# Attention values of a hybrid encoder layer: one float32 matmul in place of three split passes, V staged whole

**Profile.** How to read it: one execution, slowest core, us unless ns; L and a number is a source line. 1 busy time by engine, 2 the same in 40 slices (tenths; PEclk the granted TensorE clock), 3 DMA queues, 4 the chain that set the end, 5 groups by cost and what they waited for, 6 DMA issues and landing times.

```text
span 800.7 us, 12804 instructions; the slowest of 8 cores (784.0 to 800.7 us)
## 1 busy us (share of the span) xinstructions
PE 722.6 (90%) x5230; PEld 699.9 (87%) x5230; DVE 498.0 (62%) x919; ACT 290.0 (36%) x475; POOL 103.2 (13%) x105
## 2 busy tenths in 40 slices
PE   1889999999999999999777898979699999999992
PEld 1889999999999999989677787859599999999992
DVE  5678566666767752675765876685655555554335
ACT  2244141514333333243443444533533333332210
POOL 0000000000000000101543444460000000000003
PEclk9989999999999999999697898869788898889997
DMA  8841222222313014257976764833236444544401
GB/s 230 225 147 60 82 94 89 67 87 76 126 43 130 20 60 122 82 151 177 200 45 138 162 136 110 234 142 115 97 129 239 159 159 163 183 180 159 158 1 54
DMA packets 59289, 100.70 MB, mean 126 GB/s; under 512 B 9616, under 2 KB 46680, under 8 KB 53344
## 3 DMA queue, kind: packets, MB, share of 16 engines
q1 hardware_dynamic: 57280, 92.82, 40.1%
q10 hardware_dynamic: 1952, 7.08, 2.8%
HBM read 80.74 MB, written 17.18 MB: 122 GB/s over the span
## 4 chain that ended last, share of the span: by engine, by line
PE 77%; DVE 8%; SPq 4%; DMA 4%; issue 3%; ACT 3%; POOL 1%; DVEq 0%; POOLq 0%; ACTq 0%
PE psum L793 21%; PE psum L795 20%; PE psum L794 20%; DMA kB<-c_lo_rows 2%; PE psum L874 2%; PE psum L788 2%; SPq L518 1%; POOL p_lo L757 1%; PE psum L939 1%; SPq L586 1%; PE psum L940 1%; PE psum L961 1%; PE psum L963 1%; PE psum L838 1%; PE psum L857 1%
## 5 line engine op out<-in xcount | busy, mean ns | idle before, releaser
L1868 DVE TENSOR_TENSOR s_lo<-s_raw,s_hi 128x2048 fp32r<-128x2048 f32 x37 | 86.7, 2343 | 85.4 <-ACT s_hi L1406 85.2
L1406 ACT ACTIVATE s_hi<-s_raw 128x2048 fp32r<-128x2048 f32 x35 | 67.0, 1915 | 123.4 <-PE psum L795 123.4
L793 PE MATMUL psum<-h_hi,s_hi 128*128 128x264 f32 x352 | 105.4, 299 | 2.3 <-DVE h_lo L1947 2.3
L794 PE MATMUL psum<-h_lo,s_hi 128*128 128x264 f32 x352 | 105.4, 299 | 0.0
L795 PE MATMUL psum<-h_hi,s_lo 128*128 128x264 f32 x352 | 105.2, 299 | 0.0
L793 PE MATMUL psum<-hT_hi,wx_hi 128*128 128x256 f32 (+1 forms) x320 | 94.4, 295 | 5.3 <-DVE hT_lo L1517 2.7
L795 PE MATMUL psum<-hT_hi,wx_lo 128*128 128x256 f32 (+1 forms) x320 | 92.6, 289 | 0.0
L794 PE MATMUL psum<-hT_lo,wx_hi 128*128 128x256 f32 (+1 forms) x320 | 92.6, 289 | 0.0
L757 POOL TENSOR_TENSOR p_lo<-p_raw,p_hi 128x512 fp32r<-128x512 f32 (+2 forms) x54 | 72.5, 1350 | 64.9 <-ACT p_hi L1348 64.7
L793 PEld LDWEIGHTS psum<-h_hi,s_hi 128*128 128x128 f32 x352 | 73.4, 208 | 2.3 <-issue 2.3
L793 PE MATMUL psum<-hT_hi,wk_hi 128*128 128x256 f32 (+2 forms) x248 | 74.1, 299 | 0.9 <-DVE wk_lo L1512 0.9
(11 more groups left out here) (276 smaller groups left out, 1775.7 us busy)
## 6 DMA issues: line engine op xcount, KB each, us to landing
s_raw<-in_w_stream SPq DMA_DIRECT2D x37, 1024.0 KB, 5.8
v<-v_rows SPq DMA_DIRECT2D x6, 1152.0 KB, 11.7
xb<-in_x_win ACTq DMA_DIRECT2D x13, 512.0 KB, 3.9
v_rows<-v_stage SPq DMA_DIRECT2D x16, 384.0 KB, 2.3
w_raw<-in_w_ch SPq DMA_DIRECT2D x10, 512.0 KB, 4.1
kB<-k_hi_ch SPq DMA_DIRECT2D x6, 592.0 KB
kA<-k_hi_ch SPq DMA_DIRECT2D x6, 592.0 KB, 6.6
kA<-k_lo_ch SPq DMA_DIRECT2D x6, 592.0 KB, 8.8
```

Of the source, the lines that this page charges most:

```text
L793: pe.matmul(out, lhs[0], rhs[0], start=first, stop=False)
L794: pe.matmul(out, lhs[0], rhs[1], start=False, stop=False)
L1406: a.activation(s_hi[u % HR][:, :, :], s_raw[u % RR][:, :, :], ACT.Copy).then_inc(s_hi_done, 1)
L1868: v.tensor_tensor(s_lo[u % HR][:, :, :], s_raw[u % RR][:, :, :], raw_view(s_hi[u % HR][:, :, :]), ALU.subtract).then_inc(s_lo_done, 1)
```

**Old kernel.**

| | us |
|---|---|
| median of three runs | 799.15 |
| the runs | 797.68, 799.15, 808.28 |
| profiled execution, span on core 1 | 800.7 |
| shortest span of the eight cores in it | 784.0 |
| TensorE busy (PE) | 722.6 (90%) |
| VectorE busy (DVE) | 498.0 (62%) |
| ScalarE busy (ACT) | 290.0 (36%) |
| GpSimd busy (POOL) | 103.2 (13%) |

**Task.**

```python
def fox_attend(q, k, v, c_q, c_k, pos_q, pos_k):
    s = jnp.einsum('bqhd,bkhd->bhqk', q, k).astype(jnp.float32) * (HEAD_DIM ** -0.5)
    s = s + jnp.swapaxes(c_q, 1, 2)[..., :, None] - jnp.swapaxes(c_k, 1, 2)[..., None, :]
    s = jnp.where(pos_k[None, :] <= pos_q[:, None], s, -jnp.inf)
    p = jax.nn.softmax(s, axis=-1)
    return jnp.einsum('bhqk,bkhd->bqhd', p.astype(v.dtype), v)
```

**Modification.** The probabilities are no longer split. ScalarE makes one exponential per unit, `p_exp`, GpSimd's subtraction is gone, and `values` issues one float32 matmul per block. V is stored as 64 numbers per head and row in place of 128: ScalarE copies a tile into one of two `v_stage` buffers, and SP stores that both to `v_rows` and to `out_v`; VectorE has no part in it. Cached V goes from its input straight to `v_rows`. GpSimd is left with the three roots `rr`. The diff, cut to its core:

```diff
 # SP: V of a head
-        sp.dma_start(raw_view(vS[i])[:, 0:KB - 1, 0:2 * HD],
-                     v_rows[0:(KB - 1) * P, h].rearrange("(i p) c -> p i c", p=P)).then_inc(v_in[i], 16)
+        sp.dma_start(vS[i][:, 0:KB - 1, 0:HD], v_rows[0:(KB - 1) * P, h].rearrange("(i p) c -> p i c", p=P)).then_inc(v_in[i], 16)
...
 # SP: a tile of V, and cached V
-                    sp.dma_start(v_rows[row0:row0 + r], vst[0:r, :, :]).then_inc(v_out, 16)
+                    sp.dma_start(v_rows[row0:row0 + r].rearrange("t h c -> t (h c)"), vst[i % 2][0:r, :]).then_inc(v_out[i % 2], 16)
...
-                        sp.dma_start(v_rows[SEQ + j * P:SEQ + (j + 1) * P], cvst[:, :, :]).then_inc(cv_out, 16)
+                        sp.dma_start(v_rows[SEQ + j * P:SEQ + (j + 1) * P].rearrange("t h c -> t (h c)"),
+                                     t["cache_v"][j * P:(j + 1) * P]).then_inc(cv_out, 16)
...
 # GpSimd, the loop over units
-            pool.wait_ge(p_hi_done, n + 1)
...
-            g.tensor_tensor(p_lo[:, n % NP_RING, 0:w], p_raw[:, n % NP_RING, 0:w], raw_view(p_hi[:, n % NP_RING, 0:w]),
-                            ALU.subtract).then_inc(p_lo_done, 1)
...
+        for c, (r, _, _, _) in enumerate(CHUNK):
+            pool.wait_ge(ss_done, c + 1)
+            g.tensor_tensor(rr[0:r, :], ssum[0:r, :], half[0:r, :], ALU.pow).then_inc(rr_done, 1)
...
 # TensorE, values(n)
-            pe.wait_ge(p_lo_done, n + 1)
+            pe.wait_ge(p_done, n + 1)
...
-                hi, lo = vS[i][:, kb, HD:3 * HD], vS[i][:, kb, 0:HD]
-                ph, pl = p_hi[:, n % NP_RING, a:a + w], p_lo[:, n % NP_RING, a:a + w]
-                out = bank(o_bank(h))[:, q0:q0 + w]
-                pe.matmul(out, hi, ph, start=first, stop=False)
-                pe.matmul(out[0:HD, :], lo, ph, start=False, stop=False)
-                mm = pe.matmul(out, hi, pl, start=False, stop=last)
+                mm = pe.matmul(bank(o_bank(h))[:, q0:q0 + w], vS[i][:, kb, :], p_exp[:, n % NP_RING, a:a + w], start=first, stop=last)
...
 # ScalarE: a tile of V, and the exponentials of a unit
-                a.activation(high(vst, r), heads_of(src[0:r, 0:FOX_W]), ACT.Copy).then_inc(hi_ev, 1)
+                if i >= 2:
+                    act.wait_ge(v_out[i % 2], v_stored(i - 2))
+                take(n, vst[i % 2][0:r, :], src[0:r, 0:FOX_W])
...
-            a.activation(p_raw[:, n % NP_RING, 0:w], src, ACT.Exp)
-            a.activation(p_hi[:, n % NP_RING, 0:w], src, ACT.Exp).then_inc(p_hi_done, 1)
+            a.activation(p_exp[:, n % NP_RING, 0:w], src, ACT.Exp).then_inc(p_done, 1)
...
 # VectorE: the low half of V
-                ins = v.tensor_tensor(vst[0:r, :, 0:HD], heads_of(src[0:r, 0:FOX_W]), vst[0:r, :, HD:], ALU.subtract)
```

More of the change, by code:

```diff
@@ L265, in build @@
     ck = [put(f"cache_k{i}", "raw", i * FOX_W * 4, [P, FOX_W]) for i in range(2)]
-    cvt, cvst = put("cache_v", "raw", 2 * FOX_W * 4, [P, FOX_W]), put("cache_v_stage", "raw", 3 * FOX_W * 4, [P, FH, 2 * HD])
     cv = put("cv", "cv", 0, [P, CB, MIX])
-    vst = put("v_stage", "vst", 0, [P, FH, 2 * HD])
+    vst = [put(f"v_stage{i}", "vst", i * FOX_W * 4, [P, FOX_W]) for i in range(2)]
     xw = put("xw", "xwbt", 0, [P, 2, SSD_W])
@@ L409, in build @@
     a_mm, a_red, max_done, max_tr, max_row = sem("max_scores"), sem("max_reduced"), sem("max_done"), sem("max_transposed"), sem("max_rows")
-    s_mm, p_hi_done, p_lo_done, pv = sem("scores"), sem("p_hi_done"), sem("p_lo_done"), sem("values")
+    s_mm, p_done, pv = sem("scores"), sem("p_done"), sem("values")
     o_copied, o_done = sem("o_copied"), sem("o_done")
@@ L488, in build, with v_stored @@
     assert VT == list(range(TILES))
[L491 to L498, removed]
+    HI = {g: n for n, g in enumerate(g for g in GROUPS if g[1] in ("k", "q", "ck"))}
+    def v_stored(tile):
+        return 16 * sum(2 if j >= 14 else 1 for j in range(tile % 2, tile + 1, 2))
     def rows_bank(tile):
@@ L639, in _ @@
                     if (kind, i) == ("ko", 0):
-                        sp.wait_ge(v_out, 16 * TILES)
+                        for tile in (TILES - 2, TILES - 1):
+                            sp.wait_ge(v_out[tile % 2], v_stored(tile))
                         sp.dma_start(stin[:, :, :], t["state_ssm"]).then_inc(st_in, 16)
@@ L742, in _ @@
             pool.wait_ge(sets_clear, 2 * i + 1)
-            for to, value in ((kA[i][:, KUSED:KCOLS], 0.0), (vS[i][:, :, 2 * HD:3 * HD], 1.0)):
-                cp.step(g.memset(raw_view(to), value))
+            cp.step(g.memset(raw_view(kA[i][:, KUSED:KCOLS]), 0.0))
+            cp.step(g.memset(vS[i][:, :, HD:2 * HD], 1.0))
             if i == 0:
                 queries_clear(i)
-            g.memset(raw_view(vS[i][DEC:P, KB - 1, 0:2 * HD]), 0.0).then_inc(sets_clear, 1)
+            g.memset(vS[i][DEC:P, KB - 1, 0:HD], 0.0).then_inc(sets_clear, 1)
             pool.wait_ge(sets_clear, 2 * i + 2)
-        for n in range(NUNITS):
-            h, unit = unit_at(n)
-            w = unit_columns(unit)[1]
-            pool.wait_ge(p_hi_done, n + 1)
-            if n >= NP_RING:
-                pool.wait_ge(pv, n - NP_RING + 1)
-            g.tensor_tensor(p_lo[:, n % NP_RING, 0:w], p_raw[:, n % NP_RING, 0:w], raw_view(p_hi[:, n % NP_RING, 0:w]),
-                            ALU.subtract).then_inc(p_lo_done, 1)
-            if n in SCAN_ROOT:
-                c = SCAN_ROOT[n]
-                r = CHUNK[c][0]
-                pool.wait_ge(ss_done, c + 1)
-                g.tensor_tensor(rr[0:r, :], ssum[0:r, :], half[0:r, :], ALU.pow).then_inc(rr_done, 1)
+        for c, (r, _, _, _) in enumerate(CHUNK):
+            pool.wait_ge(ss_done, c + 1)
+            g.tensor_tensor(rr[0:r, :], ssum[0:r, :], half[0:r, :], ALU.pow).then_inc(rr_done, 1)
         for m, r3, order in ((mom3, rstd3, MID_ORDER), (mom4, rstd4, ROW_ORDER)):
@@ L1300, in _ @@
                     h_high(SAMPLE_T)
-                if (kind, i) == ("k", 2) and s in CACHE_V:
-                    cache_v(CACHE_V[s])
                 if s < OWN and pos == 9:
@@ L1523, in group_low @@
             src = bank(n % RING)
-            if kind not in ("k", "q", "ck", "v"):
+            if kind not in ("k", "q", "ck"):
                 return
@@ L1722, in _ @@
                     prefix_state(s - 1)
-                if (kind, i) == ("k", 2) and s in CACHE_V:
-                    cache_v_low(CACHE_V[s])
                 if s < OWN and pos == 9:
```

56 lines of the change are left out of this document (14 added, 42 removed).

**Estimate beforehand.** In the attention heads TensorE waits for a transfer, GpSimd's `p_lo` or VectorE and partly runs at half clock. Terms 0 + 0 - 4.5 - 4 + 1 - 9 = -16.5 took 800.7 to 784.2, less 1.5: 783 us, range 775 to 797.

**After the run.** Change in run time: -2.9%.

The changed kernel takes **774.03 us** (median of four runs, 771.17 to 777.68) against 798.66 us of the kernel before beside it. The ratio is 0.9714, with a 95% interval of 0.9684 to 0.9744: 2.9% faster, clear of noise. Applied to the 799.15 us of the forecast it gives 776.3 us. The forecast said 783, range 775 to 797, with 0.40 on faster by over 2% and 0.55 on within 2%; it came out faster. (Some executions, of either kernel, run one die at a lower granted clock throughout; ratios and readings leave them out.)

A forecast was written before the change was run, and what follows sets the result against it.

The forecast's parts named there:

- until head 0: Projection until 385 us: VectorE loses 17 subtractions for V, covered by TensorE's work; 0 (-1 to 0).
- heads 0 and 1: Head 1's end hangs on head 2's keys landing at 422.6; 1.2 us earlier landing against +1.2 for units: 0 (-3 to +3).
- head 4: TensorE pays for the float32 product and gains nothing: +1 us (-3.5 if core 1 loses its wait for head 5's queries, +1.5).
- head 5: Without `p_lo` TensorE is the bound: 4.8 us scores and 10.1 us values, 14.9 in place of 21.7, -6.8 us.
- Heads 2 and 3: VectorE quicker without `p_lo`, TensorE's waits mostly gone and clock falls shorter: -4.5 and -4.0 us, each +1 to -5.5.
- The float32 product: In `values`, one float32 matmul for three: 0.88 us per full unit at high clock; a head costs +1.3, at low clock +3.5.
- rival C: V in 256-byte rows takes as long or longer, up to 5 us fall on head 2's keys: 788 us; chance 0.06.
- The hand-over: Behind head 5: picks at 1.8 us for 3.58, and 1 us more for the output projection's start, -2.8 us.
- B: Clock falls in heads 2 and 3 as before, since the next head's max still leaves gaps: 791 us; chance 0.21.
- E: Projection waits for streamed weights or VectorE's last split, 5 of 9 us go, heads 2 and 3 as B: 796 us; 0.05.
- F: Float32 product makes TensorE the bound of all heads at the low clock: 21 us slower, some 820 us; chance 0.05.
- D: Head 1's landing comes 3 us earlier and core 1's head 4 gets like core 2's: 775 us; chance 0.15.

The follow-up runs named there:

- second pair: Both kernels run once more unchanged on one chip, each with a profile: before 794.56 us, changed kernel 773.63 us, ratio 0.9698.
- the wide rows: Changed kernel with V in 512-byte rows again, each tile stored twice side by side and not split: 773.02 us, ratio 0.9745.
- the run with the late stores: Changed kernel with the four small stores of ends moved behind the keys, queries and V of head 2 in SP's queue: 785.63 us, ratio 0.9895.
- the early ones: Changed kernel with the four small stores of ends issued earlier, ahead of V of head 0: 775.75 us, ratio 0.973.

**Why the prediction was right and where it was not.**

Slowest core against slowest core, in us, the forecast's terms beside the first pair of profiles (before, core 1; after, core 5) and the second (before, core 5; after, core 1):

| stretch | forecast | first pair | second pair |
|---|---|---|---|
| until head 0 | 0 | -1.4 | -0.4 |
| heads 0 and 1 | 0 | 54.5 to 58.4: +3.9 | 57.5 to 57.3: -0.2 |
| head 2 | -4.5 | 27.9 to 22.4: -5.5 | 27.6 to 22.3: -5.3 |
| head 3 | -4.0 | 25.5 to 20.8: -4.7 | 25.3 to 21.0: -4.3 |
| head 4 | +1 | 20.5 to 22.7: +2.2 | 20.1 to 21.9: +1.8 |
| head 5 | -6.8 | 21.7 to 14.9: -6.8 | 21.7 to 14.9: -6.8 |
| from the first pick on | -2.2 | 265.3 to 252.7: -12.6 | 254.1 to 252.6: -1.5 |
| sum | -16.5 | -24.9 | -16.7 |

- **GpSimd's subtraction** (heads 2, 3, 5): right in mechanism and nearly in size. VectorE is slowed by it, TensorE waits for VectorE, and the clock falls after the wait; the run with it put back shows this, though the fall does not follow on every core. Head 5 waits for the subtraction itself: the chain of the earlier trace rows shows the wait, and the run with it put back that the work without the wait leaves TensorE's 14.6 us alone. Its 14.9 us came out to the tenth, although the 4.8 us for the scores are reached only with seven units at 0.48 and two at 0.7, not nine at 0.48. Heads 2 and 3 gained 0.3 to 1 us more than their terms.
- **The float32 product**: 0.88 us per full unit at the high clock was forecast, 0.86 measured. The Trainium skill (FP8 and Floating Point Precision, TensorE Precision Notes) has four passes for true float32, which for three passes of 0.70 us is an estimate of 0.93; the row was nearer. The price of a head, 1.3 us, is 0.9 to 1.4.
- **Heads 0 and 1**: the term 0 hides two errors. I named one wait, the landing of head 2's keys, and took it to be behind slow stores in the queue. There are two: ScalarE also waits for those stores, 2.96 us before and 9.85 after, so that a faster head 0 only waits longer. I had read the waits of TensorE and not those of ScalarE. And the keys of head 2 did land 2.8 us later (425.4 against 422.6), which I had written down as the mark of rival C; the wide rows show that C is false all the same. The mark was not specific to its cause.
- **Until head 0**: forecast 0 (-1 to 0), measured -1.7 and -1.9 by the mean of the eight cores. "What covers them are TensorE's 353 of 365 us" was too strong a reason for nothing.
- **Head 4**: the gain was left to chance and came out that way: 16 us on six of eight cores in the first profile, 22.4 and 22.7 on the other two, which set the time.
- **Behind the heads**: the step "the 260 us behind keep their length" failed in the first pair, by some 11 us, for what lay in that one execution of before (the clock of 0.82). The clock column of the earlier trace rows had said 0.88 for it against 0.99 ahead of the heads, and I used the stretch as if it were the kernel's own. The hand-over itself came as forecast, and was then partly given back. The picks went from 3.5 us (535.40 to 538.91) to 1.8, and the first 11 records of the projection from 2.35 us to 1.20: -2.9 where -2.8 was forecast. But the step failed in the second pair too, where all of it is worth -1.5. Some 30 us on, TensorE waits 5.1 us for ScalarE's `xb` and then 2.0 to 2.3 us for VectorE's `h_lo`, in both kernels alike, and the half clock around these waits lasts 10.2 us before and 13.7 after, as rows of core 1 and core 5 in the first pair show (the second pair has the same lengths):

```profile
538.91:541.26 2.35, 2.35 (x11) 2.35 (x11) 1.74 (x4) 2.02 (x3) 0.00 (x0) 0.51 0.00 0
568.50:575.30 6.80, 3.20 (x15) 3.08 (x16) 4.50 (x16) 2.48 (x2) 1.65 (x3) 0.50 0.00 0
578.80:582.20 3.40, 3.40 (x18) 3.40 (x17) 3.30 (x10) 2.21 (x5) 0.00 (x0) 0.50 0.00 0
```

```profile
524.90:526.10 1.20, 1.20 (x11) 1.20 (x10) 1.20 (x1) 0.00 (x0) 0.00 (x0) 1.00 0.80 335
556.00:569.70 13.70, 10.71 (x52) 10.21 (x53) 9.89 (x21) 7.33 (x13) 0.72 (x2) 0.50 0.00 0
```

  TensorE is busy 10.7 us at the half clock there in place of 6.6. I estimate from it a loss of some 2 us, half of the difference. Why the half clock lasts longer no run shows.
- **The sum**: -16.5 us against -16.7 in the clean pair is closer than it deserves. Medians moved by 24 us on both chips where the changed kernel itself ran. The mean over the eight cores of the second pair moved by 21.5 us (788.5 to 767.0), 1.9 of them ahead of the heads and 3.7 in heads 0 and 1, where the forecast has 0; its slowest core after is one with the long head 4, and the lowest run of the first series takes 771.17 us. Heads 0 and 1 are the part that the runs don't settle: by the same mean they moved by only -0.2 in the first pair. A sum made on one core of one execution misses that the time is the worst of eight draws. The forecast of 783 us stood on the border of 2%, with more of the chance within it; the time came out 7 us beyond, more by what the sum had at nothing and by the draw of cores than by the heads that it was about.
- **The rivals**: B, the clock falling anyway, is refuted (1.00 in heads 2 and 3); so are E, as the projection starts behind the picks without a wait, and F. D's 775 us is the nearest number, but not for its reasons: the keys of head 2 came no earlier, and the slowest core kept its wait in head 4.

**What to carry to other kernels.**

A helper engine that is far from busy can still set the time, by slowing another engine's instructions and by the wait that it adds: taking GpSimd's 72 us of subtractions out of the chain here bought some 24 us, although TensorE had to pay 1 us per head for it. When a wait "for nothing the profile shows" stands on the bounding engine, read the waits of the engine that feeds it, and look for an output store whose source is overwritten; a small copy on an idle engine made that wait vanish, made two of the stores quick besides, and was worth 14 to 18 us on the changed kernel and 6 to 7 on the kernel before. Sum over stretches only after asking of each whether its clock belongs to the kernel, and on more than one core.

**What was not expected of the hardware.**

- Four stores in runs of 12 and 60 bytes, all eight cores writing theirs at about the same time, took 8 to 19 us from issue to landing in the run with the late stores, up to 25.9 us on core 7 with the early ones, and left the loads behind them at 29 GB/s with the DMA engines at a busy share of 1.02. With the 1792 packets of 12 bytes made into 256 of 84 all four took 1.9 to 5.4 us from the same place in the queue, also the two whose 60-byte runs were as before.
- V of a head landed after 10.5 us with 1152 KB in 512-byte rows and after 10.6 us with 576 KB in 256-byte rows.
- The granted clock has stretches of 15 us at 0.82 in some executions: 113 matmul records in 15 us, against 44 in the 5 us at full clock behind them. The kernel before had them in one profile and not in the other.
- Slowing works both ways: GpSimd's subtraction took 1.33 us on average and 2.5 beside VectorE's weight splits (10.01 us for four), which themselves went from 2.29 to 3.24 us.
